# Expert weights take turns through eight buffers instead of six, with single-expert groups one pair earlier

**Trace summary.** One profiled execution on the slowest core, in us unless ns is written; L12 is line 12 of the kernel. 1 busy time (PEld: TensorE's weight loads), 2 busy tenths in 40 slices (PEclk: granted clock), 3 DMA queues, 4 the chain that ended last, 5 costly groups with the idle time before them and its releaser, 6 DMA issues.

```text
span 1879.5 us, 21669 instructions
## 1 busy us (share of the span) xinstructions
PE 1777.6 (95%) x8467; PEld 1056.4 (56%) x8467; DVE 639.6 (34%) x988; ACT 458.3 (24%) x624; POOL 123.1 (7%) x209
## 2 busy tenths in 40 slices
PE   7989999999999999999999989999889999889896
PEld 6776888777678878885543334333334433333333
DVE  2476666537666664032311111111111111011112
ACT  3363333315543333242211101111101101110111
POOL 1031111102111112001000000000000000000000
PEclk9999999999999998999999999999999999999999
DMA  7144777632367675452699999799999799999995
GB/s 274 68 157 152 246 236 252 214 135 90 112 204 259 225 253 206 166 233 95 264 407 428 429 429 382 311 428 429 429 429 417 313 428 429 429 428 428 429 429 238
DMA packets 116349, 559.50 MB, mean 298 GB/s; under 512 B 7460, under 2 KB 52800, under 8 KB 91576
## 3 DMA queue, kind: packets, MB, share of 16 engines
q1 hardware_dynamic: 105904, 526.47, 69.5%
q0 software_dynamic: 9728, 31.94, 5.4%
q10 hardware_dynamic: 648, 0.14, 0.0%
HBM read 557.45 MB, written 1.06 MB: 297 GB/s over the span
## 4 chain that ended last, share of the span: by engine, by line
PE 68%; DMA 20%; DVE 5%; issue 4%; ACT 2%; POOL 0%; ACTq 0%; SPq 0%; DVEq 0%; POOLq 0%
DMA ring<-w_down 15%; PE PA L1917 10%; PE PB L1917 8%; PE PA L1955 5%; DMA ring<-w_gate_up 5%; PE PB L1955 4%; PE PA L1528 4%; PE PC L1528 2%; PE PA L1737 2%; PE PD L1737 2%; PE PA L1738 2%; PE PD L1738 2%; PE PD L1744 2%; PE PA L1744 2%; PE PB L1528 1%
## 5 line engine op out<-in xcount | busy, mean ns | idle before, releaser
L1917 PE MATMUL PB<-ring,HT 128*64 128x512 f32 x1088 | 242.6, 596 | 16.1 <-DMA ring<-w_gate_up 16.1
L1917 PE MATMUL PA<-ring,HT 128*64 128x512 f32 x1088 | 238.2, 594 | 0.0
L1050 DVE TENSOR_TENSOR ring_rounded<-ring,ring_rounded 128x4096 fp32r<-128x4096 f32 (+2 forms) x48 | 191.1, 3981 | 110.6 <-ACT ring_rounded L737 110.6
L737 ACT ACTIVATE ring_rounded<-ring 128x4096 fp32r<-128x4096 f32 (+2 forms) x48 | 156.8, 3271 | 65.1 <-PE PD L1774 39.5
L1917 PEld LDWEIGHTS PB<-ring,HT 128*64 128x64 f32 x1088 | 74.8, 137 | 174.1 <-issue 139.9
L1917 PEld LDWEIGHTS PA<-ring,HT 128*64 128x64 f32 x1088 | 76.6, 137 | 148.5 <-issue 148.5
L1955 PE MATMUL PA<-ring,HT 128*64 128x512 f32 x464 | 129.3, 652 | 29.5 <-DMA ring<-w_down 28.5
L952 ACT ACTIVATE gla<-gla 128x512 f32<-128x512 f32 x34 | 21.4, 630 | 487.8 <-DVE gla L1436 487.8
L1436 DVE TENSOR_SCALAR gla<-PA 128x512 f32<-128x512 f32 x17 | 11.8, 692 | 314.4 <-PE PA L1925 314.4
L1955 PE MATMUL PB<-ring,HT 128*64 128x512 f32 x464 | 116.9, 592 | 0.0
L1452 DVE COPY POSTG<-PB 128x512 f32<-128x512 f32 x17 | 11.8, 692 | 268.4 <-PE PB L1955 268.4
(11 more groups left out here) (449 smaller groups left out, 2782.1 us busy)
## 6 DMA issues: line engine op xcount, KB each, us to landing
ring<-w_gate_up SPq DMA_DIRECT2D x128, 2048.0 KB, 17.2
ring<-w_down SPq DMA_DIRECT2D x58, 2048.0 KB, 22.0
ring<-w_in SPq DMA_DIRECT2D x36, 1024.0 KB, 7.4
prob<-w_ada POOLq DMA_DIRECT2D x96, 256.0 KB, 3.9
ring<-w_gate SPq DMA_DIRECT2D x22, 1024.0 KB, 7.6
ring<-w_up SPq DMA_DIRECT2D x22, 1024.0 KB, 10.0
ring<-w_down SPq DMA_DIRECT2D x14, 1024.0 KB, 8.2
ring<-w_out SPq DMA_DIRECT2D x12, 1024.0 KB, 7.5
```

The lines of the kernel that those rows point to most:

```text
L737: A_(to, w, ACT.Copy).then_inc(S_["w_coarse"], 1)
L1050: v.tensor_tensor(rest, w, rounding, ALU.subtract).then_inc(S_["w_fine"], 1)
L1917: last = mm((PA, PB)[x][h * SLOTS:(h + 1) * SLOTS, u, :], XT[:, c, x * SLOTS:(x + 1) * SLOTS], expert_slot[slot][:, at:at + BANK], start=c ...
```

**Timings so far.**

| What | Value |
|---|---|
| Median of 3 runs | 1874.95 us |
| Span of the profiled execution | 1879.5 us |
| PE busy | 1777.6 us (95%) |
| DVE, ACT, POOL busy | 34%, 24%, 7% |
| HBM read | 557.45 MB, 297 GB/s over the span |
| gate/up chunks | 128 transfers of 2048 KB |
| Chain that ended last | PE 68%, DMA 20% (w_down 15%, w_gate_up 5%) |

**Reference program.**

```python
def moe_ffn(h, w_router, b_router, w_gate_up, b_gate_up, w_down, b_down):
    logits = xt @ w_router + b_router
    top_v, top_i = lax.top_k(logits, TOP_K)          # TOP_K = 4 of N_EXPERTS = 32
    gates = jax.nn.softmax(top_v, axis=-1)
...
    def expert_block(args):
        xb, e = args
        hdn = xb @ w_gate_up[e] + b_gate_up[e]       # 1024 -> 2048
        return clamped_swiglu(hdn) @ w_down[e] + b_down[e]   # 1024 -> 1024
...
    out = zeros.at[tok_sorted].add(y[dest] * g_sorted[:, None])
```

**Modification.** The mixed pairs that are known when the program is built (0 to 7) now take their chunks round all eight slots, in an order written out by a planning function, and a chunk waits for the one that stood eight places before it. The single groups take the next six slots of the same order, wait six places back, and count `chunk_used` like all others; `spare_used` is gone. SyncE and TensorE have the known pairs written out one by one instead of in loops. The single groups stand after pair 2 and pair 6 (counted from 0) instead of pair 3 and pair 7. Pair 7, the last known one, follows the second single groups with eight slots; the loop over the pairs behind it goes round six slots as before.

```diff
-LEADS = LEAD // 2, LEAD
+LEADS = 3, LEAD - 1
...
+EXPERT_RING = (0, 1, 3, 4, SPARE_SLOT[0], 2, SPARE_SLOT[1], 5)
...
+def expert_slots():
...
+    at, filled, groups, plan = 0, list(FIRST_LOADS), [[0] * EXPERT_SLOTS for _ in LEADS], {}
...
+    def take(slots):
+        out = []
+        for s in slots:
+            filled[s] += 1
+            out.append((s, filled[s], tuple(g[s] for g in groups)))
+        return out
...
+    for m in range(1, LEAD + 1):
+        if m in LEADS:
+            slots = [EXPERT_RING[(at + n) % EXPERT_SLOTS] for n in range(CHUNKS_SAME)]
+            plan["single", LEADS.index(m)] = [(s, filled[s], tuple(g[s] for g in groups)) for s in slots]
+            for s in slots:
+                groups[LEADS.index(m)][s] = 1
+            at += CHUNKS_SAME
+        ring = EXPERT_SLOTS if m < LEAD else RING
+        plan["mixed", m] = take([EXPERT_RING[(at + n % ring) % EXPERT_SLOTS] for n in range(CHUNKS_MIXED)])
+        at += CHUNKS_MIXED
+    return plan
...
-            def load_mixed(m, others, free):
+            def load_mixed(m, others, behind):
...
+                G, start = m + others, m * CHUNKS_MIXED + others * CHUNKS_SAME
+                slots = [s for s, _, _ in EXPERT_PLAN["mixed", m if isinstance(m, int) else LEAD]]
...
-                        load_up(experts[x], c, EXPERT_SLOT[(4 * x + c) % RING], used(free[4 * x + c]))
+                        load_up(experts[x], c, slots[4 * x + c], used(start + 4 * x + c - behind + 1))
...
-                        load_down(e, q, EXPERT_SLOT[n % RING], used(free[n]))
...
+                        load_down(e, q, slots[n], used(start + n - behind + 1))
...
-                    load_up(e, c, EXPERT_SLOT[c], used(start + c - RING + 1))
+                    load_up(e, c, slots[c], used(start + c - CHUNKS_SAME + 1))
...
-                    load_down(e, q, SPARE_SLOT[q], (S_["spare_used"], 2 * h + q + 1))
...
-            load_mixed(1, 0, (5, 6, 7, 8, 10, 12, 13, 14, 15, 16, 17, 18))
-            with sp.Fori(2, LEADS[0]) as m:
-                load_next(m, 0)
+                    load_down(e, q, slots[4 + q], used(start + 4 + q - CHUNKS_SAME + 1))
+
+            for m in range(1, LEADS[0]):
+                load_mixed(m, 0, EXPERT_SLOTS)
...
+            for m in range(*LEADS):
+                load_mixed(m, same, EXPERT_SLOTS)
...
+            for m in range(LEADS[1], LEAD):
+                load_mixed(m, same + late, EXPERT_SLOTS)
             with sp.Fori(LEAD, mixed) as m:
-                load_next(m, same + late)
+                load_mixed(m, same + late, RING)
...
-                    last.then_inc(S_["chunk_used"], 1 if k < 3 else CHUNKS_SAME - 3)
+                    last.then_inc(S_["chunk_used"], 1)
...
+            def loaded(chunk, fills, counts):
...
+                value = 16 * chunk[1] + fills
+                for single, count in zip(chunk[2], counts):
+                    if single:
+                        value = value + count * 16
+                return value
...
-            with pe.Fori(1, LEADS[0]) as m:
-                mixed_pair(m, 0)
+            for m in range(1, LEADS[0]):
+                mixed_pair(m, 0, ())
```

More of the change, by code:

```diff
@@ L186 @@
 FIRST_LOADS = [sum(s == n for pair in FIRST_UP + FIRST_DOWN for s in pair) for n in range(EXPERT_SLOTS)]
+EXPERT_RING = (0, 1, 3, 4, SPARE_SLOT[0], 2, SPARE_SLOT[1], 5)
[18 more added lines that the diff above has]
+    return plan
+EXPERT_PLAN = expert_slots()
 USED = ([(n, 1 + (n in ("gv_proj", "gr_proj"))) for n in ("q_proj", "v_proj", "k_proj", "gv_proj", "gqk_proj", "gr_proj")]
@@ L354, in sem @@
             return S_[name]
-        for name in (*PER, *PERG, "chunk_used", "spare_used"):
+        for name in (*PER, *PERG, "chunk_used"):
             sem(name)
@@ L536, in _ @@
             mixed, same, late = pair_counts(sp)
-            def load_mixed(m, others, free):
-                G, experts = m + others, []
+            def load_mixed(m, others, behind):
+                G, start = m + others, m * CHUNKS_MIXED + others * CHUNKS_SAME
+                slots = [s for s, _, _ in EXPERT_PLAN["mixed", m if isinstance(m, int) else LEAD]]
+                experts = []
                 for x in range(2):
@@ L547, in load_mixed, with load_one @@
                         n = 8 + 2 * q + x
-                        load_down(e, q, EXPERT_SLOT[n % RING], used(free[n]))
[L550 to L555, removed]
+                        load_down(e, q, slots[n], used(start + n - behind + 1))
+            def load_one(h, lead, group):
                 G, start = h + lead, lead * CHUNKS_MIXED + h * CHUNKS_SAME
+                slots = [s for s, _, _ in EXPERT_PLAN["single", group]]
                 e = expert(G, 0)
                 for c in range(4):
-                    load_up(e, c, EXPERT_SLOT[c], used(start + c - RING + 1))
+                    load_up(e, c, slots[c], used(start + c - CHUNKS_SAME + 1))
                 for q in range(2):
-                    load_down(e, q, SPARE_SLOT[q], (S_["spare_used"], 2 * h + q + 1))
-            load_mixed(1, 0, (5, 6, 7, 8, 10, 12, 13, 14, 15, 16, 17, 18))
-            with sp.Fori(2, LEADS[0]) as m:
-                load_next(m, 0)
+                    load_down(e, q, slots[4 + q], used(start + 4 + q - CHUNKS_SAME + 1))
+            for m in range(1, LEADS[0]):
+                load_mixed(m, 0, EXPERT_SLOTS)
             with sp.Fori(0, same) as h:
-                load_one(h, LEADS[0])
-            with sp.Fori(*LEADS) as m:
-                load_next(m, same)
+                load_one(h, LEADS[0], 0)
+            for m in range(*LEADS):
+                load_mixed(m, same, EXPERT_SLOTS)
             with sp.Fori(0, late) as h:
-                load_one(h + same, LEADS[1])
+                load_one(h + same, LEADS[1], 1)
+            for m in range(LEADS[1], LEAD):
+                load_mixed(m, same + late, EXPERT_SLOTS)
             with sp.Fori(LEAD, mixed) as m:
-                load_next(m, same + late)
+                load_mixed(m, same + late, RING)
             for t in range(T):
@@ L1429, in _, with items_pair @@
             take_rows(0)
-            def items_pair(G, summed, used):
+            def items_pair(G, used):
                 for x in range(2):
@@ L1450, in items_pair @@
                 take_rows(G + 1)
-                dve.wait_ge(S_[summed], used)
+                dve.wait_ge(S_["chunk_used"], used)
                 v.tensor_copy(YP[:, BANK:D], PB[:, 0, :]).then_inc(S_["yp_dve"], 1)
@@ L1455, in _ @@
             with dve.Fori(0, LEADS[0]) as m:
-                items_pair(m, "chunk_used", m * CHUNKS_MIXED + CHUNKS_MIXED)
+                items_pair(m, m * CHUNKS_MIXED + CHUNKS_MIXED)
             with dve.Fori(0, same) as h:
-                items_pair(h + LEADS[0], "spare_used", h * 2 + 4)
+                items_pair(h + LEADS[0], h * CHUNKS_SAME + (LEADS[0] * CHUNKS_MIXED + CHUNKS_SAME))
             with dve.Fori(*LEADS) as m:
-                items_pair(m + same, "chunk_used", m * CHUNKS_MIXED + same * CHUNKS_SAME + CHUNKS_MIXED)
+                items_pair(m + same, m * CHUNKS_MIXED + same * CHUNKS_SAME + CHUNKS_MIXED)
             with dve.Fori(0, late) as h:
-                items_pair(h + same + LEADS[1], "spare_used", (h + same) * 2 + 4)
-            with dve.Fori(LEAD, mixed) as m:
-                items_pair(m + same + late, "chunk_used", m * CHUNKS_MIXED + (same + late) * CHUNKS_SAME + CHUNKS_MIXED)
+                items_pair(h + same + LEADS[1], (h + same) * CHUNKS_SAME + (LEADS[1] * CHUNKS_MIXED + CHUNKS_SAME))
+            with dve.Fori(LEADS[1], mixed) as m:
+                items_pair(m + same + late, m * CHUNKS_MIXED + (same + late) * CHUNKS_SAME + CHUNKS_MIXED)
             residual(L, 1, POST_FFN, None)
@@ new lines, in down_pairs, with mixed_pair @@
+            def down_pairs(slots, values, x_of):
+                return ([[slots[4 + q]] * 2 for q in range(2)], [[values[4 + q]] * 2 for q in range(2)]) if x_of == 1 else \
+                    ([slots[8 + 2 * q:10 + 2 * q] for q in range(2)], [values[8 + 2 * q:10 + 2 * q] for q in range(2)])
+            def mixed_pair(m, others, counts):
+                used, tail = S_["chunk_used"], not isinstance(m, int)
+                plan = EXPERT_PLAN["mixed", LEAD if tail else m]
+                fills = (m - LEAD) * 32 if tail else 0
+                slots, values = [s for s, _, _ in plan], [loaded(chunk, fills, counts) for chunk in plan]
+                items_pair(m + others, two_experts, (slots, values), (*down_pairs(slots, values, 2), (used, 2), (used, 2)))
@@ L2025, in _, with same_pair @@
             mixed, same, late = pair_counts(pe)
[L2027 to L2031, removed]
+            def same_pair(h, before, group, counts):
+                used, plan = S_["chunk_used"], EXPERT_PLAN["single", group]
+                slots, values = [s for s, _, _ in plan], [loaded(chunk, h * 16 + 16, counts) for chunk in plan]
```

(18 more changed lines are left out.)

**Estimate beforehand.** From about 1040 us the stream of expert weights, at 428 GB/s, was taken to set the pace. The sum was 1874.95 - 9.8 + 1 - 2 = about 1864 us, with a range of 1856 to 1870 us.

**After the run.** Run time went down by 0.78%.

The changed kernel took 1859.92 us, the median of 4 runs (1857.71 to 1868.12), against 1875.35 us for the kernel before (4 runs, 1872.25 to 1878.55). The ratio is 0.9922, with a 95% interval of 0.9896 to 0.9948: 10 to 20 us faster.

What follows compares the result with a forecast made beforehand.

Steps and rivals of the forecast that it cites:

- Two chunks at the first group: After the first single-expert group, the stream stands two chunks further ahead: 9.8 us gained, about 1 us perhaps lost next down phase.
- The early stop: Early in the expert stage the stream loses 2.3 us; about 2 us of it were forecast to come back.
- Nothing at the second group: After the second single-expert group no gain counted, as the six-slot loop holds the two chunks back; 1855 us if kept.
- The written-out code: Fetching it or computing wait values delays TensorE over 2 us a pair in seven pairs: 1880 us; chance of slower 0.05.

**Why the prediction was right.**

The prediction was 1864 us with 1856 to 1870 as its range, and the kernel took 1859.92 us. Its sum had a gain of 10.8 us: 9.8 less 1 at the first single-expert group, 2 early in the stage and nothing at the second group. The medians give 15.4 us. In the two profiles the time in which the stream stood still fell by 12.8 us: 8.7 at the first group, 2.3 early, 1.8 at the second. So the mechanism was right, and the gain was put 2 to 5 us too low.

**The main cause** of the gain is that chunks wait for products eight places back instead of six, so that behind a single-expert group the stream of weights stands two chunks (9.8 us at 429 GB/s) further ahead. With the old waits put back, and the slot order, the written-out code and the new places left in, the kernel took 1871.04 us: 11 of the 15 us were gone (8.7 us against a second set of runs of the changed kernel, 1862.35 us). The stage is paced by the stream, so only the time in which the stream stands still counts. In the profiles it stood still for 34.5 us before and 21.7 us after, 12.8 us less, and the stage became 13.3 us shorter, 965.2 to 951.9 us.

**Two chunks at the first group: right.** The prediction put 9.8 us there less 1 us in the next down phase (the products with `w_down`, made in two halves of two chunks each, or of one in a single-expert group). The stops at that group fell from 18.2 to 9.5 us, and to 6.2 us in a second execution of the changed kernel; no stop was seen in the down phase that follows, so the 1 us was not lost. That 8.7 us comes so near to the forecast 8.8 is in part luck, since both profiles hold a stretch at half clock by the group. Executions without one there have 16.1 us with the old waits put back and 6.2 us in the changed kernel: 9.9 us, the two chunks. The queue's own issues in the changed kernel show where the two chunks come from (start and length in us, SPq as the engine that issues, the tile written and the weights read; a line with a longer time holds several issues):

```profile
1119.85 0.33 SPq L537 DMA_DIRECT2D consts_slot<-w_gate_up  x1
1126.72 0.33 SPq L537 DMA_DIRECT2D ring<-w_gate_up  x1
1134.15 0.33 SPq L537 DMA_DIRECT2D arena<-w_down  x1
```

These are the seventh, eighth and ninth chunk of the pair behind the group. The first two go out as the two halves of the group's down phase end, the third as TensorE finishes the first gate/up chunk of the pair, which it began at 1130.39. Before, the seventh had to wait for the first chunk of the pair, which TensorE began at 1190.01, and the stream stood from about 1183 to 1195:

```profile
1185.00:1190.00 5.00, 5.00 (x18) 1.93 (x16) 1.22 (x3) 0.00 (x0) 0.00 (x0) 1.00 0.00 0
1190.00:1195.00 5.00, 5.00 (x25) 1.71 (x26) 0.00 (x0) 1.67 (x2) 0.00 (x0) 1.00 0.01 2
```

**The early stop: right.** 2 us were forecast to come back, and the 2.3 us of before are not there after.

**Nothing at the second group: right in kind, short by 1 to 2 us.** The prediction said that the loop, which still goes round six slots, takes back what one pair on eight slots gains. It does: with the old waits for pair 7 alone the kernel took 1862.23 us, 2.3 us more, not the 9.8 us of two chunks. With pairs 8 and 9 on eight slots as well it took 1851.96 us where the changed kernel took 1862.35 us on the same chip, 10.4 us less. An earlier set of runs of the two, not made beside each other, has only 3.3 us between them (1856.6 and 1859.92 us), while the traces agree on the stops at the second group: 8.2 and 7.1 us fewer. So the changed kernel leaves a gain there, and its size is known to some microseconds only. The forecast of nothing was a little low for this reason: the prediction put the release by the down products of pair 7 at 45 us after the start of the pair, the end of the run of products that begins at 1231.55 us in the trace before. But that run is the second half of the down phase. The third chunk of the loop's first pair waits for the first half, which ends where the run begins, 41.5 us after the pair's start. The trace after shows such a release at the first group, where the first half of the down phase ended and the issue followed it, at 1119.85. The old stream, later by its longer stop, was not held up at that point (427 to 429 GB/s from 1500 to 1520 us in the trace before), so a part of the lead stays: 1.8 us of stops (12.2 instead of 14.0). Both of these executions had a stretch at half clock just ahead of the group (5.35 and 5.10 us for the first down products of the pair there). Of the executions without it, the changed kernel has 10.7 us, the one with the old waits for pair 7 alone 11.9, and the one with all old waits 11.7, so 1.0 to 1.2 us there.

**The written-out code: no cost seen.** The prediction named it as the way to a slower kernel. Pairs that wait for nothing start 52.3 us apart in both kernels, as here, after the first group:

```profile
1130.39 13.88 PE PA L1947 x64
...
1182.64 13.88 PE PA L1947 x64
...
1234.90 13.88 PE PA L1947 x64
```

These rows of the chain (start, us, what) are the first gate/up products of pairs 3, 4 and 5. They also show the lead at work: three pairs in a row run at TensorE's own pace, until in pair 6 a down chunk, issued at 1301.22, lands only 32.29 us later. (Such a DMA row of the chain runs from a transfer's issue to its landing. TensorE works on meanwhile: here it stood idle for 2.63 us at the end of it.)

**What stays open.** With the old waits put back, the kernel is still 4.3 us faster than before (1871.04 against 1875.38 us, ratio 0.9973, 0.9954 to 0.9991). In the two traces the clock of TensorE goes with it: the first down products behind the last chunk ahead of each group took 5.35 us before, and 3.65 us with the old waits put back. At the first group, before and then with the old waits:

```profile
1121.34 5.35 PE PA L1955 x16
```

```profile
1060.53 3.65 PE PA L1993 x16
```

With these 1.7 us more at a group came 2.1 and 2.3 us more of a standing stream (18.2 against 16.1, 14.0 against 11.7). These 4.4 us are the whole difference of the stops between the two profiles. Whether the new order brings that about in most runs, or these two executions happened to differ, was not settled. The rest of what the medians give beyond the stops (15.4 against 12.8 us) is not assigned either.

**Why the runs spread.** The profiled execution of the changed kernel is 11.7 us longer than its second one (1866.2 against 1854.5 us of span). 6.8 us of that lie ahead of the experts: pair 0 begins at 914.30 against 907.49. Of the rest, 3.3 us are at the first group. The windows of the first execution there, and behind them its chain in order of time (start, us, what):

```profile
1070.00:1075.00 5.00, 5.00 (x11) 1.45 (x10) 0.00 (x0) 0.00 (x0) 0.00 (x0) 0.88 1.01 429
1075.00:1080.00 5.00, 5.00 (x15) 1.59 (x16) 0.00 (x0) 1.67 (x2) 0.00 (x0) 0.50 1.02 436
```

```profile
1075.66 6.06 PE PA L1947 x16
1081.72 3.43 PE PB L1947 x16
```

and the same first products in the second execution:

```profile
1068.04 3.58 PE PA L1947 x16
```

The granted clock fell to half, 1.2 of 2.4 GHz, and the first products took 6.06 us instead of 3.58. The products that follow run at the usual 3.43 us, but the delay stays in the group, and the stream waits for what comes behind it: 9.5 us of stops against 6.2 us. The other executions on eight slots fall on the same two sides: with pairs 8 and 9 on eight slots too, 6.02 us for these products goes with 9.6 us of stops and 3.58 us with 6.1; with the old waits for pair 7 alone it is 5.28 us and 8.4; with the groups at their old places 3.58 us and 5.8. The Trainium skill, "TensorE: Matmul & The Clock Gate", section "Part 1: The HAM clock gate (the "warmup" mystery)", says that the clock falls to half behind idleness of TensorE. The traces agree in part: before, 0.67 was granted from 1120 to 1125 us, behind 2.70 us in which TensorE stood idle for a chunk. But behind idle times of 2.53 and 2.71 us in the same trace, ahead of 1286.34 and 1345.08 us, the products took the 3.65 us of full clock. And the drop at 1075 us does not come behind such a wait: the profile has TensorE busy for all 5.00 us of each window from 1055 on. A cause for it was not found.

**What to carry to other kernels.**

When a stream of transfers sets the pace, add up the time in which it stands still, place by place, and count what a change does to that sum; here it gave the length of the stage within 3 us for eight profiles. More slots help only where the consumer falls behind for a while, and the gain is kept only if the larger lookahead lasts until the consumer has used up the lead. Going back to a smaller ring one pair later left 1 to 2 us of the 9.8, while two pairs more on the large ring took away another 7 to 8 us of stops. And compare profiles with one another only after a look at the granted clock at the places that matter: a product 1.7 to 2.5 us longer there moved the stops of a group by 2 to 3 us.

**What the runs showed of the hardware.**

The stream of 2 MB chunks kept 428 to 429 GB/s over 200 us, with a DMA share of 1.01. The Trainium skill, "DMA: Bandwidth & Descriptors", section "Specifications", gives 435 GB/s as the ceiling of the fabric, and the trace agrees with it to 1.4%. The same table gives about 358 GB/s as the limit of HBM for one core, worked out as half of what a stack gives to two. With one core at work the trace is 20% above that, so here the measurement decides.

What half clock for a few microseconds cost was a matter of the place. At the first products of a group, 2.5 us longer came with 3.3 us more of a standing stream. In pairs that wait for the stream anyway it left none: from 1600 to 1800 us the mean granted clock was 0.98, and the stream ran at 429 GB/s.
